# Factors one over the root mean square of token block 2: computed on GpSimd instead of ScalarE and VectorE

### What does this kernel compute?

```python
def _rmsnorm(x, g):
    xf = x.astype(jnp.float32)
    y = xf * lax.rsqrt(jnp.mean(xf * xf, axis=-1, keepdims=True) + EPS) * g.astype(jnp.float32)
    return y.astype(x.dtype)

def _layer(x, ...):                       # x: (1, 2048, 1024) and (8, 4, 1024)
    u = _rmsnorm(x, g_mix)
    z = u @ w_in + b_in
    q, k, v, xb, yb = jnp.split(z, [Q_END, K_END, V_END, X_END], axis=-1)
    ...
    xc, nconv = _causal_conv(xb, conv_prefix, conv_w, conv_b)
    r = jax.nn.sigmoid(_block_diag(xc, w_a, b_a))
    ig = jax.nn.sigmoid(_block_diag(xc, w_i, b_i))
    log_a = -LRU_C * r * jax.nn.softplus(-lam)
    a, bterm = jnp.exp(log_a), jnp.sqrt(-jnp.expm1(2.0 * log_a)) * (ig * xc)
    h = lax.scan(a * h + bterm)           # over all tokens, in order
```

### What was edited?

GpSimd computes the factors of stage 3 (block 2's 512 tokens, a 128x4 tile) by a power of -0.5 and one Newton step, six small chained instructions; ScalarE's root and VectorE's reciprocal for that stage go. Before storing the result, GpSimd waits until the three other stages are stored. Calls on TensorE, ScalarE and VectorE also change places in their lists, with no call added or dropped beside those two; a part of that is shown.

```diff
+        ms_x = place("ms_x", [P, 3, BLK // P])
...
+            def rstds_last():
+
+                m0, m1 = STAGES[3]
+                ms, y, half = ms_x[:, 0, :], ms_x[:, 1, :], ms_x[:, 2, :]
+                pool.wait_ge(sq_done, len(ROWS))
+                link(TS(ms, sum_x[:, m0:m1], 1.0 / DM, EPS, ALU.mult, ALU.add))
+                link(TT(y, ms, half, ALU.pow))
+                link(TT(ms, ms, y, ALU.mult))
+                link(TT(ms, ms, y, ALU.mult))
+                link(TS(ms, ms, -0.5, 1.5, ALU.mult, ALU.add))
+                pool.wait_ge(rstd_ready, 3)
+                TT(rstd_x[:, m0:m1], y, ms, ALU.mult).then_inc(rstd_ready, 1)
...
+            nc.gpsimd.memset(ms_x[:, 2, :], -0.5)
...
             load_rows(12)
+            rstds_last()
             load_consts(0, 9)
...
             x_step(2, 0)
             x_step(2, 1)
+            x_step(2, 2)
             gates(4)
-            x_step(2, 2)
             x_step(2, 3)
+            gates(5)
+            along(3)
             x_step(2, 4)
-            along(3)
-            gates(5)
             x_step(2, 5)
             gates(6)
             x_step(2, 6)
             along(2)
             x_step(2, 7)
+            gates(7)
             x_step(3, 0)
-            gates(7)
...
             x_tile(22)
             rows(10)
-            x_tile(23)
-            keep_along(3)
             decay(5)
             rows(11)
+            keep_along(3)
             rows(12)
-            stds(3)
+            x_tile(23)
             x_tile(24)
             x_tile(25)
+            x_tile(26)
             keep_along(2)
-            x_tile(26)
...
             x_norm(2)
-            rstds(3)
+            x_tile(25)
             x_norm(3)
```

More of the change, by code:

```diff
@@ L847, in _ @@
             x_step(1, 1)
+            x_step(1, 2)
             gates(0)
-            x_step(1, 2)
             x_step(1, 3)
             x_step(1, 4)
+            gates(1)
             along(1)
-            gates(1)
             x_step(1, 5)
+            x_step(1, 6)
             gates(2)
-            x_step(1, 6)
             x_step(1, 7)
@@ L884, in _ @@
             x_step(4, 2)
+            x_step(4, 3)
             gates(9)
-            x_step(4, 3)
             x_step(4, 4)
@@ L893, in _ @@
             in_unit(0)
+            in_unit(1)
             gates(12)
-            in_unit(1)
             in_unit(2)
@@ L904, in _ @@
             in_unit(5)
-            smp_scores()
             probs_T(0, 0)
             gates(16)
+            smp_scores()
+            in_unit(6)
             probs_T(0, 1)
-            in_unit(6)
+            gates(17)
             probs_T(1, 0)
-            gates(17)
             scores(2)
@@ L919, in _ @@
             scores(3)
-            attend(0)
             in_unit(8)
             smp_attend()
+            attend(0)
             in_unit(9)
@@ L930, in _ @@
             out_unit(0, 0, 2)
+            attend(3)
             out_unit(1, 0, 2)
-            attend(3)
             out_unit(2, 0, 2)
@@ L1205, in _ @@
             x_tile(9)
+            stds(0)
             x_tile(10)
-            stds(0)
             rows(0)
+            x_tile(11)
             keep_along(0)
             rows(1)
-            x_tile(11)
             rows(2)
@@ L1222, in _ @@
             x_tile(18)
+            rows(4)
             x_tile(19)
-            rows(4)
             decay(1)
             rows(5)
-            keep_along(1)
             x_tile(20)
             x_tile(21)
+            keep_along(1)
             decay(2)
@@ L1254, in _ @@
             x_tile(29)
+            decay(7)
             x_tile(30)
-            decay(7)
             x_tile(31)
@@ L1266, in _ @@
             in_read_unit(0)
+            in_read_unit(1)
             decay(12)
-            in_read_unit(1)
             in_read_unit(2)
@@ L1278, in _ @@
             exps(1)
+            decay(16)
+            in_read_unit(5)
             probs_T(0)
-            in_read_unit(5)
             norms(1)
             probs_Tb(0)
-            decay(16)
+            in_read_unit(6)
             smp_exps()
-            in_read_unit(6)
+            gelu_square(0)
             probs_T(1)
@@ L1288, in _ @@
             probs_Tb(1)
-            gelu_square(0)
             decay(18)
             exps(2)
-            in_read_unit(7)
             decay(19)
             root(4)
-            gelu_square(1)
-            split(10)
             norms(2)
-            gelu(0)
+            in_read_unit(7)
+            exps(3)
             smp_hi()
             attn_hi(0)
-            in_read_unit(8)
-            exps(3)
-            gelu(1)
+            split(10)
+            gelu(0)
+            gelu_square(1)
             probs_T(2)
@@ L1306, in _ @@
             probs_Tb(2)
+            in_read_unit(8)
             attn_hi(1)
             gelu_square(2)
+            gelu(1)
             split(11)
@@ L1315, in _ @@
             split(13)
+            gelu(2)
+            lru_hi(1)
             in_read_unit(9)
-            gelu(2)
+            gelu_square(3)
             attn_hi(3)
-            gelu_square(3)
+            split(14)
+            lru_hi(2)
             gelu(3)
-            lru_hi(1)
-            lru_hi(2)
             lru_hi(3)
-            split(14)
             for m, u in enumerate(U_O):
@@ L1682, in _ @@
             x_tile(9)
+            x_tile(10)
             z_block(0)
@@ L1685, in _ @@
             tap(1)
+            x_tile(11)
+            tap(2)
             taps(0, 1)
-            x_tile(10)
+            taps(2, 1)
+            tap(3)
+            taps(2, 2)
             taps(0, 2)
+            x_tile(12)
             taps(0, 3)
-            x_tile(11)
             taps(1, 1)
-            x_tile(12)
             x_tile(13)
-            tap(2)
+            taps(3, 1)
+            x_tile(14)
+            rstds(1)
+            taps(3, 2)
+            x_tile(15)
             taps(1, 2)
-            tap(3)
-            taps(3, 1)
-            rstds(1)
+            x_tile(16)
+            x_tile(17)
             taps(1, 3)
[L1700 to L1703, removed]
             taps(2, 3)
-            x_tile(15)
-            x_tile(16)
+            gated(0)
+            x_tile(18)
             taps(3, 3)
-            gated(0)
-            x_tile(17)
-            x_tile(18)
+            gated(1)
             x_tile(19)
-            gated(1)
             x_tile(20)
@@ L1721, in _ @@
             taps(4, 2)
+            taps(6, 1)
             gated(3)
@@ L1726, in _ @@
             taps(7, 1)
-            taps(6, 1)
             taps(5, 2)
@@ L1732, in _ @@
             taps(6, 3)
+            taps(7, 3)
             rstds(2)
             scan(0)
+            x_tile(22)
+            gated(4)
             x_norm(0)
-            x_tile(22)
+            gated(5)
+            x_norm(1)
             x_tile(23)
[L1738 to L1741, removed]
+            x_tile(24)
             x_norm(2)
-            rstds(3)
+            x_tile(25)
             x_norm(3)
-            x_tile(24)
             x_norm(4)
             z_block(2)
+            x_tile(26)
+            x_tile(27)
+            x_tile(28)
             x_norm(5)
-            x_tile(25)
             x_norm(6)
             tap(8)
-            x_tile(26)
-            x_tile(27)
+            tap(9)
+            x_tile(29)
             taps(8, 1)
-            x_tile(28)
-            x_tile(29)
-            x_tile(30)
[L1758 to L1763, removed]
+            taps(9, 1)
+            taps(8, 2)
+            taps(8, 3)
+            x_norm(7)
+            gated(6)
+            x_tile(30)
+            taps(9, 2)
             x_tile(31)
-            taps(9, 2)
             tap(10)
@@ L1773, in _ @@
             tap(11)
+            gated(8)
             taps(11, 1)
-            z_rest()
-            gated(8)
             taps(11, 2)
@@ L1779, in _ @@
             gated(9)
+            z_rest()
             tap(12)
@@ L1782, in _ @@
             taps(12, 1)
+            taps(13, 1)
             gated(10)
-            taps(13, 1)
             tap(14)
             taps(12, 2)
-            z_own()
[L1788 to L1793, removed]
+            taps(14, 1)
+            taps(12, 3)
+            gated(11)
+            taps(13, 2)
+            tap(15)
+            taps(14, 2)
+            taps(15, 1)
+            z_own()
             taps(13, 3)
-            taps(15, 1)
+            taps(15, 2)
             taps(14, 3)
-            taps(15, 2)
+            scan(2)
             taps(15, 3)
-            scan(2)
             softmax_1(0)
@@ L1804, in _ @@
             gated(14)
+            taps(16, 1)
             recips(0)
-            taps(16, 1)
             softmax_1(1)
+            taps(16, 2)
             gated(15)
@@ L1810, in _ @@
             taps(17, 1)
-            taps(16, 2)
             tap(18)
+            taps(17, 2)
             taps(18, 1)
             tap(19)
+            taps(19, 1)
             taps(18, 2)
-            taps(19, 1)
-            taps(17, 2)
```

(24 more changed lines are left out.)

### Where does the old version spend its time?

The page is one execution under the profiler, slowest core; times in us unless marked ns, Lnnn a source line. Parts: engine busy times, 40 slices in busy tenths (PEclk is TensorE's granted clock), DMA queues, the critical chain, the costliest instruction groups (busy, mean ns, idle before and its releaser), DMA issues.

```text
span 413.7 us, 6997 instructions; the slowest of 8 cores (410.2 to 413.7 us)
## 1 busy us (share of the span) xinstructions
PE 399.5 (97%) x2704; PEld 352.3 (85%) x2704; DVE 312.9 (76%) x590; ACT 265.5 (64%) x455; POOL 24.9 (6%) x54
## 2 busy tenths in 40 slices
PE   8999999999999999988999999999999999999992
PEld 3887757778877768658999999999999999999991
DVE  2889869999999889798979777777777766555403
ACT  4955999998759699997876445454454545445301
POOL 4411011320000002000000000000000000000000
PEclk9999999999999999999999999999999999999996
DMA  7976754460004324149764555565556657653002
GB/s 200 283 268 149 282 204 153 130 218 2 0 6 152 109 93 128 53 129 328 218 232 145 197 183 174 181 198 172 190 163 190 182 159 211 189 194 92 2 0 103
DMA packets 18864, 64.76 MB, mean 157 GB/s; under 512 B 2492, under 2 KB 2780, under 8 KB 18832
## 3 DMA queue, kind: packets, MB, share of 16 engines
q1 hardware_dynamic: 15840, 55.48, 42.3%
q0 software_dynamic: 2704, 8.66, 6.2%
q10 hardware_dynamic: 288, 0.18, 0.2%
HBM read 63.10 MB, written 1.34 MB: 156 GB/s over the span
## 4 chain that ended last, share of the span: by engine, by line
PE 61%; DVE 14%; ACT 11%; DMA 10%; issue 2%; POOL 0%; DVEq 0%; ACTq 0%
PE bank L635 17%; PE bank L636 17%; PE bank L637 17%; PE bank L725 8%; DMA xrow<-in_x_tok 4%; DMA raw_a<-in_xh 3%; DVE qq L1500 2%; DVE xc L1468 2%; ACT xrow L999 2%; DMA w_raw<-in_units 2%; DMA vec<-in_vecs 2%; PE bank L679 1%; ACT ii L1074 1%; DVE xo L1406 1%; DVE x_lo L1391 1%
## 5 line engine op out<-in xcount | busy, mean ns | idle before, releaser
L1029 ACT ACTIVATE w_hi<-w_raw 128x1024 fp32r<-128x1024 f32 (+1 forms) x76 | 78.7, 1036 | 87.4 <-PE bank L637 86.5
L1382 DVE TENSOR_TENSOR w_lo<-w_raw,w_hi 128x1024 fp32r<-128x1024 f32 (+1 forms) x76 | 90.4, 1190 | 16.1 <-ACT w_hi L1029 16.1
L635 PE MATMUL bank<-u_hi,w_hi 128*128 128x260 f32 x352 | 99.7, 283 | 0.4 <-DVE u_lo L1874 0.3
L636 PE MATMUL bank<-u_lo,w_hi 128*128 128x260 f32 x352 | 99.4, 282 | 0.0
L637 PE MATMUL bank<-u_hi,w_lo 128*128 128x260 f32 x352 | 99.3, 282 | 0.0
L635 PEld LDWEIGHTS bank<-u_hi,w_hi 128*128 128x128 f32 x352 | 66.2, 188 | 0.9 <-DVE u_lo L1874 0.8
L637 PEld LDWEIGHTS bank<-u_hi,w_lo 128*128 128x128 f32 x352 | 66.3, 188 | 0.0
L636 PEld LDWEIGHTS bank<-u_lo,w_hi 128*128 128x128 f32 x352 | 66.1, 188 | 0.0
L635 PE MATMUL bank<-x_hi,wx_hi 128*128 128x512 f32 (+2 forms) x160 | 59.3, 371 | 0.6 <-DVE wx_lo L1376 0.6
L636 PE MATMUL bank<-x_lo,wx_hi 128*128 128x512 f32 (+2 forms) x160 | 55.9, 349 | 0.0
L637 PE MATMUL bank<-x_hi,wx_lo 128*128 128x512 f32 (+2 forms) x160 | 55.6, 347 | 0.0
(11 more groups left out here) (237 smaller groups left out, 669.0 us busy)
## 6 DMA issues: line engine op xcount, KB each, us to landing
w_raw<-in_units SPq DMA_DIRECT2D x70, 512.0 KB, 4.4
w_raw<-in_units SPq DMA_DIRECT2D x16, 448.0 KB, 3.6
xrow<-in_x_tok POOLq DMA_DIRECT2D x12, 512.0 KB, 4.8
head<-in_head SPq DMA_DIRECT2D x8, 512.0 KB, 10.9
xo<-in_xl SPq DMA_DIRECT2D x4, 516.0 KB, 3.8
raw_a<-in_xh SPq DMA_DIRECT2D x4, 512.0 KB, 12.3
raw_b<-in_xh SPq DMA_DIRECT2D x4, 512.0 KB, 10.5
hT<-in_xl POOLq DMA_DIRECT2D x1, 1040.0 KB, 6.8
```

What stands on the lines that cost most here:

```text
L635: MM(out, wh, xh, start=first, stop=False)
L636: MM(out, wh, xl, start=False, stop=False)
L1029: A(dst[:, 0:m], raw(n)[:, 0:m], ACT.Copy).then_inc(whi_ready, 1)
L1382: TT(dst[:, 0:m], raw(n)[:, 0:m], hi[:, 0:m], ALU.subtract).then_inc(w_ready, 1)
```

### How long did it take before?

| what | value |
|---|---|
| time, median of 3 | 416.71 us |
| the profiled execution | 415.97 us |
| its span, slowest core (core 2) | 413.7 us |
| TensorE matmul busy | 399.5 us (97%) |
| VectorE busy | 312.9 us (76%) |
| ScalarE busy | 265.5 us (64%) |
| GpSimd busy | 24.9 us (6%) |
| chain that ended last | TensorE 61%, VectorE 14%, ScalarE 11%, DMA 10%, issue 2% |

### What did the forecast say?

The prediction took TensorE, full from 60 to 104 us, as the bound there, and ScalarE from 146 to 190 us. It summed 416.71 - 0.7 (new orders) + 0.3 (wait at the spreading) = 416.3 us, range 413.6 to 418.4 us.

### What happened to the run time?

About level: a run takes 0.5% more time than it did.

The change makes the kernel slower. Over 20 runs of each, the kernel after takes 419.42 us (median) and the kernel before 417.56 us; the ratio is 1.005, with a 95% interval of 1.0037 to 1.0063. That is about 2.1 us (0.005 of 417.56). Ratios leave out the executions in which half of the chip ran slow, so they differ a little from the quotient of the medians.

The account below looks back on a forecast made before the run.

Parts of the forecast that it names:

- the size of GpSimd's chain: Block 2's factors on GpSimd: two instructions of 0.66 us and four of 0.25 to 0.5, 2.3 to 3.3 us.
- a wait of 0.3 us: At the spreading of block 2's factors: TensorE's wait for factors up to 1 us later, counted as 0.3 us lost.
- The side step on the sums: Block 2's sums of squares: ScalarE squares the last tokens ahead of one feature tile, finishing them about 0.6 us sooner.
- The claim that the 2.9 us freed on ScalarE buy nothing in that stretch: From 60 to 104 us: removing block 2's root and two table loads, 2.9 us, does not shorten TensorE's full list.
- The gain of 0.7 us from 146 to 190 us: Where ScalarE sets the pace and TensorE idles 3.4 us: the new orders gain about 0.7 us.
- The strongest way to the other side: At the spreading: GpSimd's power takes several microseconds, TensorE stands, 3 us longer, 419.7 us; slower by over 0.5% given 0.13.

### Why was the prediction wrong?

It forecast 416.3 us from 416.71 us, no real difference. The kernel was 0.5% slower, about 2.1 us.

**The main cause** is that GpSimd hands over block 2's factors too late: a chain of six small instructions takes 3.9 to 5.2 us where ScalarE's table load and root and VectorE's reciprocal took 1.8 to 2.1 us, and TensorE, which has no slack there, waits with its matmuls in every core, 1.1 to 2.2 us in the profiled execution and 0.7 to 1.7 us in another. With the four instructions of the Newton step left out and all else as changed, that wait was gone in all cores and the time went from 419.44 to 416.76 us, beside 416.70 us for the kernel before on the same chip. With GpSimd's factors put into the old kernel, and no other call moved, TensorE needed about 2 us longer from one spreading to the next in the six cores with a full clock, and the ratio was 1.0049 (1.0018 to 1.008), as large as the change's 1.005. That was on a chip whose granted clock also fell behind the wait in three cores, so its size is not the wait's alone.

**The step that failed: the size of GpSimd's chain, and so of the wait.** The prediction took 2.3 to 3.3 us for the six instructions (0.66 us for each of two scalar ones, 0.25 to 0.5 us for each of the other four) and counted a wait of 0.3 us. In the slowest core the chain took 4.81 us: 0.83 us for the two scalar ones, 1.44 us for the power, 2.12 us for the three products, and 0.42 us in the gaps. Two terms were mis-sized. The power, which the prediction called unpriced, was summed like a product and took 1.05 to 1.61 us in most cores and about 2.05 us in some. And the price of a product, 0.25 us, was read in GpSimd's setup from three additions of the same size, two of which ran before VectorE had begun. The rows just below them, core 2 of the kernel before, have VectorE at work (GpSimd first, then VectorE):

```profile
8.21 0.52 POOL L571 TENSOR_TENSOR cbias<-cbias,vec 128x4 f32<-128x4 f32 x1
8.81 0.52 POOL L572 TENSOR_TENSOR cbias<-cbias,vec 128x4 f32<-128x4 f32 x1
```
```profile
7.93 0.75 DVE L1389 SCALAR_TENSOR_TENSOR x_lo<-head,vec,x_hi 128x512 fp32r<-128x512 f32 x1 [7.93 <-ACT x_hi L1037]
8.60 0.68 DVE L1376 TENSOR_TENSOR wx_lo<-head,wx_hi 128x512 fp32r<-128x512 f32 x1
```

A product and an addition took 0.52 us each, and ended at 8.73 and 9.33 us, 0.05 us behind VectorE's ends at 8.68 and 9.28 us. The higher price thus stood in the trace before the change. In the changed kernel, beside a busy VectorE, the same small instructions of the Newton step took 0.28 to 1.20 us and ended within 0.1 us behind an end of VectorE's. With GpSimd's factors in the old orders, the last two of the chain fell to 0.20 us in all eight cores, where VectorE had just gone idle. That the two engines share something is argued from these rows; no run took VectorE's work away for it. The Trainium skill, "GPSIMD Engine Reference", section "Specifications", says that GpSimd's interfaces to SBUF are shared with VectorE, with contention when a VectorE instruction has two SBUF inputs. The rows agree with it: the instructions of VectorE behind whose ends those of the Newton step ended are products and subtractions of two tiles in SBUF.

**The side step on the sums: more room than said, but only in part for the reason given.** The prediction had the sums of squares 0.6 us sooner, for one feature tile moved behind the last squares. The sums were ready 1.5 to 2.0 us ahead of the moment when TensorE's weight loads needed the factors in the cores of the kernel before, and 2.3 to 3.4 us in those after. But counted from the first product of block 0, the median core had its sums after about 76.5 us in both kernels (75.0 us in the quickest core after, 76.1 us before), and TensorE came to the spreading about 0.8 us later in the median core after. So a part of the room came from TensorE being late. It was not enough: in the slowest core the factors came 4.9 us behind the sums, the sums 3.0 us ahead of the need, and the weight loads stood the 2.0 us between.

**The claim that the 2.9 us freed on ScalarE buy nothing in that stretch held.** TensorE was full there before the change. With the Newton step left out, and so without the wait but with the 2.9 us still freed, it was full again and the kernel no faster than before, ratio 1.0002 (0.9988 to 1.0016). The Trainium skill, "ScalarE: Activation LUTs", section "What ACT_TABLE_LOAD costs", gives a switch of tables about 2.66 us, with 1.38 us of it for a drain. This case's rows do not show that drain: the last square's sum ended at 86.04 us, the load at 86.05 us ran 1.28 us and the root began 0.02 us behind it, so two switches were worth 2.6 us and not 5.3.

**The gain of 0.7 us from 146 to 190 us was wrong in sign.** A TensorE with holes was there, though the 3.4 us of the core that was read have 0.94 us in them that no other core has (the others idle 2.5 to 2.9 us). But the new orders made the holes larger: 3.2 us against 2.6 us from 160 us to the feed-forward. With only the lists from the attention on put back into their old order the ratio to the kernel before fell from the change's 1.0064 to 1.0034; the traces account for 0.5 or 0.6 us of that, and the rest is within the uncertainty of the two ratios.

**The strongest way to the other side had the right place but not the right cause, and its chance was set too low.** The prediction named a power of several microseconds, with TensorE standing at the spreading, at 419.7 us, and gave slower 0.13. TensorE did stand there. But the power took 1.05 to 2.05 us, and without the Newton step TensorE's matmuls did not wait even for a power of 2.04 us; it was the power and the Newton step together that came too late. That the median was 419.4 us is in part luck: the rival was 3 us above 416.71 us, and the measured kernel about 2.1 us above a kernel before that took 417.56 us when both were run. It was rated low because a chain with one unpriced link was counted at its cheap end, although the kernel had no slack behind it: in the slowest core its weight loads had already been waiting 0.21 us for the old factors.

What stays open: with the Newton step left out the median core is still 1.3 us longer than before (413.4 against 412.1 us) while the slowest core is only 0.5 us longer and the measured time is the same. The late orders explain about half of the 1.3 us. Most of the rest lies ahead of the second spreading, which the median core of the profiled execution reaches 79.3 us behind its first product, against 78.8 us before: three cores wait 0.68 us for a gate's value from ScalarE at 75.6 to 76.1 us, a wait that no core of the kernel before has. Which move of the early orders makes it, and why the slowest core is spared, was not tested.

### What carries over to other kernels?

An engine with 6% of use is no free place for a link of a chain that the full engine waits for: what counts is the time from the chain's first input to its last output (here six links against three, 4.8 us against 2.0), and how much earlier than needed the input is there. Take the price of a GpSimd instruction from rows where VectorE is as busy as it will be beside it (0.52 us here, and not 0.20), and treat an unpriced link as the forecast's main risk. An instruction that only polishes a result (here the Newton step) is worth its place only after asking whether the path has slack for it. And orders of calls that suit one producer of a value need not suit another: with the root back on ScalarE in the new orders the ratio was 1.0119.

### What did the runs show of the hardware?

GpSimd's power of 128x4 elements took 1.05 to 2.05 us, always beside a VectorE at work; no run shows it beside an idle one. A product of 128x4 elements on GpSimd took 0.20 us with VectorE idle and 0.28 to 1.20 us with VectorE busy, with its end 0.05 to 0.07 us behind the end of an instruction of VectorE's, while VectorE's own instructions kept their 0.75 and 0.69 us. In these rows the slowing went one way.

In some cores the granted clock fell right behind a wait of TensorE's. It was 0.66 from 50 to 55 us in core 6 of the kernel after, whose matmuls had waited 2.30 us, and 0.66 from 90 to 95 us in core 3 with GpSimd's factors in the old orders, behind a wait of 1.8 us: a part of these stretches ran at the lower of the clock's two levels, 1.2 GHz. In other cores a wait of 1.8 us had no such fall behind it.
